# Gate and up of two pairs of chunks by seven block products, in the dense feed-forward layers of a four-layer forward pass

### Which function is being tuned?

```python
S, D, FF = 256, 1024, 2816

def swiglu(x, wg, wu, wd):                      # first block, layer 0
    return (silu(x @ wg) * (x @ wu)) @ wd

def swiglu_2(x, w_gu, w_down):                  # second block, twice in each layer
    gate, up = jnp.split(x @ w_gu, 2, axis=-1)
    return (silu(gate) * up) @ w_down

for l in range(2):
    h = h + 0.5 * rmsnorm(swiglu_2(rmsnorm(h, ffn1_pre_g[l]), ffn1_w_gu[l], ffn1_w_down[l]), ffn1_post_g[l])
    h = h + mixer(h, l)                         # three attention branches, gated
    h = h + 0.5 * rmsnorm(swiglu_2(rmsnorm(h, ffn2_pre_g[l]), ffn2_w_gu[l], ffn2_w_down[l]), ffn2_post_g[l])
```

### Which lines change?

In chunks 3 and 4, and again in 7 and 8, gate and up are made as one product of a matrix of 2 by 2 blocks: two row tiles by two halves of the features on one side, two halves of the features by two chunks on the other. The form with seven block products is used: some factors are sums of blocks. Sums of the activations are made once for each layer (`sides`); sums of the weights are made in place in the raw slots by VectorE (`sum_in`), and each of the seven weight factors is split into high and low (`block_high`, `block_low`), four of them into slots that an earlier factor held. Four results are copied out of PSUM (`keep`) and joined there (`joined_*`). TensorE runs the seven products together; then follow the down products of the two chunks before the next gate and up. The walk over the chunks is written out in place of a loop.

```diff
+PAIRED = (3, 7)
...
+        def block_of(tile, slot, deep):
+            return tile[:, slot, :].rearrange("p (g c) -> p g c", g=2)[:, :, 1024 * deep:1024 * (deep + 1)]
+        kept_1 = pT[:, 1, :, :].rearrange("p t k -> p (t k)")
+        kept_5 = sc[:, 0, :, :].rearrange("p t k -> p (t k)")
+        kept_6 = sc[:, 1, :, :].rearrange("p t k -> p (t k)")
+        kept_7 = qkT[:, 0, :]
...
-                for r in range(2):
-                    both(a_side, b_side, Chunk(0, r), e, r + 1, e, r)
-                with eng.Fori(0, (N_FCH - 5) // 2) as i:
-                    for r in range(2):
-                        both(a_side, b_side, Chunk(i, 2 + r), e, i * 2 + (r + 3), e, i * 2 + (r + 2))
-                for j in range(N_FCH - 3, N_FCH - 1):
-                    both(a_side, b_side, Chunk(0, j), e, j + 1, e, j)
+                for j in range(N_FCH - 1):
+                    if j + 1 in PAIRED:
+                        paired(Chunk(0, j + 1), e, j + 1)
+                    elif j not in PAIRED:
+                        both(a_side, b_side, Chunk(0, j), e, j + 1, e, j)
...
-                    expert(0, 0, 0, True)
+                    for j in range(N_FCH - 2):
+                        c = Chunk(0, j)
+                        if j in PAIRED:
+                            side_b(c, 0, j)
+                            side_a(c, 0, j + 2)
+                        else:
+                            both(c, 0, j, 0, j + 2)
+                    n["a"] = a0 + N_FCH
+                    for j in range(N_FCH - 2, N_FCH):
+                        if ahead:
+                            ahead(j - N_FCH + 2)
+                        side_b(Chunk(0, j), 0, j)
...
+                def product(bank, high, low, slot, deep, start=False):
+                    wh = hi_a[:, slot, :].rearrange("p (g k n) -> p g k n", g=2, k=KD)
+                    wl = lo_a[:, slot, :].rearrange("p (g k n) -> p g k n", g=2, k=KD)
+                    for kk in range(4):
+                        k = 4 * deep + kk
+                        mm = split3(bank, high(kk), low(kk), wh[:, :, k, :], wl[:, :, k, :], start and kk == 0, kk == 3)
+                    mm.then_inc(s_product, 1)
+                def of_tile(tt, deep):
+                    ts = slice(tt * P, (tt + 1) * P)
+                    return lambda kk: uT_hi[:, 4 * deep + kk, ts], lambda kk: uT_lo[:, 4 * deep + kk, ts]
+                def of_sides(which):
+                    return (lambda kk: mixed(0, which)[:, kk * P:(kk + 1) * P],
+                            lambda kk: mixed(1, which)[:, kk * P:(kk + 1) * P])
+                def paired(c, e, j):
+                    own, other = (a0 + j) % 2, (a0 + j + 1) % 2
+                    done, kept = n["blocklo"], n["kept"]
+                    first, second, third = pp[:, 1, :], pp[:, 0, :], tp[:, (g0 + j + 1) % 2, :]
+                    pe.wait_ge(s_ppv, 2 * j + ppv0)
+                    pe.wait_ge(s_blocklo, done + 1)
+                    product(first, *of_tile(0, 0), own, 0, True)
+                    pe.wait_ge(s_blocklo, done + 2)
+                    pe.wait_ge(s_sidelo, n["ffn"] + 1)
+                    product(second, *of_sides(0), own, 1, True)
+                    pe.wait_ge(s_blocklo, done + 3)
+                    pe.wait_ge(s_kept, kept + 1)
+                    product(first, *of_sides(1), other, 0)
+                    pe.wait_ge(s_blocklo, done + 5)
+                    pe.wait_ge(s_kept, kept + 2)
+                    product(second, *of_sides(3), own, 0)
+                    pe.wait_ge(s_kept, kept + 3)
+                    product(first, *of_sides(2), other, 1)
+                    pe.wait_ge(s_blocklo, done + 6)
+                    pe.wait_ge(s_tlo, lo0 + j)
+                    product(third, *of_tile(0, 1), own, 1, True)
+                    pe.wait_ge(s_blocklo, done + 7)
+                    pe.wait_ge(s_kept, kept + 4)
+                    product(first, *of_tile(1, 1), other, 0)
+                    pe.sem_inc(s_pp, 4)
+                    n["blocklo"] += 7
+                    n["kept"] += 4
+                    before = Chunk(0, j - 1)
+                    enter(before)
+                    for kk in range(2):
+                        for tt in range(TT):
+                            mm = part(before, kk, tt, e, j - 1)
+                        if kk == 0:
+                            turn(c)
+                    mm.then_inc(s_bused, 1)
+                    turn(c.next(), True)
+                    down(c, e, j).then_inc(s_bused, 1)
...
+                def block_high(slot, deep, raw_slot, raw_deep):
+                    nc.scalar.activation(block_of(hi_a, slot, deep), block_of(raw_a, raw_slot, raw_deep), ACT.Copy) \
+                      .then_inc(s_blockhi, 1)
+                def sum_high(slot, deep, raw_slot, raw_deep, count):
+                    act.wait_ge(s_sum_in, n["sums"] + count)
+                    block_high(slot, deep, raw_slot, raw_deep)
+                def sides_high():
+                    act.wait_ge(s_sides, n["ffn"] + 1)
+                    for which in range(4):
+                        nc.scalar.activation(mixed(0, which), (qkT[:, 0, :], kept_6, kept_5, qkT[:, 1, :])[which],
+                                             ACT.Copy).then_inc(s_sidehi, 1)
+                def keep(dst, bank, count):
+                    act.wait_ge(s_product, n["product"] + count)
+                    nc.scalar.activation(dst, pp[:, bank, :], ACT.Copy).then_inc(s_kept, 1)
+                def joined_silu(src, tt, count, minus):
+                    act.wait_ge(s_joined, n["joined"] + count)
+                    scale = ((pre_minus if minus else pre_rstd)[:, tt:tt + 1] if scaled else -1.0 if minus else 1.0)
+                    nc.scalar.activation(src[:, 0:FCH], src[:, 0:FCH], ACT.Silu, scale=scale).then_inc(s_ppa, 1)
+                def before_pair(c, j):
+                    own, other = (a1 + j) % 2, (a1 + j + 1) % 2
+                    silu(c)
+                    act.wait_ge(s_al[own], base[own] + 32 * ((j - 2) // 2 + 1))
+                    act.wait_ge(s_al[other], base[other] + 32 * ((j - 1) // 2 + 1))
+                    block_high(own, 0, other, 0)
+                    if j == PAIRED[0]:
+                        sides_high()
+                    down_side(c)
+                    sum_high(own, 1, other, 0, 1)
+                def beside_pair(c, j):
+                    own, other = (a1 + j) % 2, (a1 + j + 1) % 2
+                    silu(c)
+                    sum_high(other, 0, other, 0, 3)
+                    sum_high(other, 1, own, 0, 2)
+                    down_side(c)
+                def paired(c, e, j):
+                    own, other = (a1 + j) % 2, (a1 + j + 1) % 2
+                    behind = c.next()
+                    beside_pair(Chunk(0, j - 1), j)
+                    keep(kept_1, 1, 1)
+                    block_high(own, 0, own, 1)
+                    keep(kept_5, 0, 2)
+                    block_high(own, 1, other, 1)
+                    keep(kept_6, 1, 3)
+                    sum_high(other, 0, other, 1, 4)
+                    joined_silu(kept_6, 0, 1, True)
+                    keep(kept_7, 1, 5)
+                    joined_silu(kept_7, 1, 2, True)
+                    joined_silu(kept_1, 0, 3, False)
+                    act.wait_ge(s_bused, c.at(bu0 - 1))
+                    hi_rows(c, hi_c if (b0 - 1 + j) % 2 else hi_b)
+                    act.wait_ge(s_product, n["product"] + 7)
+                    nc.scalar.activation(rows[:, 1, 0:FCH], pp[:, 1, 0:FCH], ACT.Silu,
+                                         scale=pre_rstd[:, 1:2] if scaled else 1.0).then_inc(s_ppa, 1)
+                    n["sums"] += 4
+                    n["product"] += 7
+                    n["joined"] += 3
+                    act.sem_inc(s_ahalf, 2)
+                    act.sem_inc(s_ahi, 2)
+                    hi_hidden(c)
+                    hi_next(c, 0)
+                    hi_hidden(behind)
+                    act.wait_ge(s_bused, behind.at(bu0 - 1))
+                    hi_rows(behind, hi_c if (b0 - 1 + j + 1) % 2 else hi_b)
+                    hi_next(c, 1)
+                    for p in range(2):
+                        hi_next(behind, p)
...
+                    if experts == 1 and isinstance(j, int) and j + 2 in PAIRED:
+                        before_pair(c, j + 2)
+                        return
+                    if experts == 1 and isinstance(j, int) and j + 1 in PAIRED:
+                        return
...
+                def block_low(slot, deep, raw_slot, raw_deep, dead=False):
+                    n["block"] += 1
+                    dve.wait_ge(s_blockhi, n["block"])
+                    nc.vector.tensor_tensor(block_of(lo_a, slot, deep), block_of(raw_a, raw_slot, raw_deep),
+                                            block_of(hi_a, slot, deep).bitcast(F32), ALU.subtract) \
+                      .then_inc(s_blocklo, 1)
+                    if dead:
```

(136 more changed lines are left out.)

### What does the profiler show before the change?

One profiled execution on the slowest core, in us unless ns is written; L12 is line 12 of the kernel. 1 busy time (PEld: TensorE's weight loads), 2 busy tenths in 40 slices (PEclk: granted clock), 3 DMA queues, 4 the chain that ended last, 5 costly groups with the idle time before them and its releaser, 6 DMA issues.

```text
span 2506.6 us, 32416 instructions
## 1 busy us (share of the span) xinstructions
PE 2466.8 (98%) x11829; PEld 2027.4 (81%) x11829; DVE 1766.2 (70%) x1750; ACT 1401.3 (56%) x1524; POOL 249.8 (10%) x317
## 2 busy tenths in 40 slices
PE   9999999999999999999999999999999999999998
PEld 7778877888888888888788788778888888888887
DVE  5854558899999989999755566875465566778544
ACT  5544445677777777777544455544444445554533
POOL 3100022000000000000240121000014110300000
PEclk9999999999999999999999999999999999999999
DMA  7455453999999999999675444355548634335541
GB/s 276 168 203 198 152 140 138 385 389 355 371 368 365 373 363 366 377 359 362 219 247 199 158 170 158 136 206 206 195 164 254 220 142 182 147 144 202 201 184 67
DMA packets 89577, 595.83 MB, mean 238 GB/s; under 512 B 11616, under 2 KB 11760, under 8 KB 22016
## 3 DMA queue, kind: packets, MB, share of 16 engines
q1 hardware_dynamic: 77760, 558.99, 58.7%
q0 software_dynamic: 11712, 35.43, 5.3%
HBM read 588.09 MB, written 6.29 MB: 237 GB/s over the span
## 4 chain that ended last, share of the span: by engine, by line
PE 86%; DVE 8%; ACT 3%; issue 2%; DMA 1%; POOL 1%; DVEq 0%; POOLq 0%; SPq 0%; ACTq 0%
PE pp L676 12%; PE pp L678 12%; PE pp L677 12%; PE pp L899 6%; PE pp L895 6%; PE pp L903 6%; PE acc L678 4%; PE acc L676 4%; PE acc L677 4%; PE acc L981 3%; PE acc L987 3%; PE acc L975 3%; DVE lo_a L2903 2%; PE tp L941 2%; PE tp L688 1%
## 5 line engine op out<-in xcount | busy, mean ns | idle before, releaser
L2367 DVE TENSOR_TENSOR lo_a<-raw_a,hi_a 128x2048 fp32r<-128x2048 f32 x282 | 648.3, 2299 | 121.6 <-ACT hi_a L1727 120.8
L676 PE MATMUL pp<-hi_a,uT_hi 128*128 128x512 f32 (+1 forms) x1444 | 575.4, 398 | 4.3 <-DVE rows L2380 1.4
L678 PE MATMUL pp<-hi_a,uT_lo 128*128 128x512 f32 (+1 forms) x1444 | 560.7, 388 | 0.0
L677 PE MATMUL pp<-lo_a,uT_hi 128*128 128x512 f32 (+1 forms) x1444 | 559.1, 387 | 0.0
L1727 ACT ACTIVATE hi_a<-raw_a 128x2048 fp32r<-128x2048 f32 x282 | 538.3, 1910 | 15.2 <-DMA raw_a<-in_moe_gu 14.0
L676 PEld LDWEIGHTS pp<-hi_a,uT_hi 128*128 128x128 f32 x1444 | 271.4, 188 | 60.5 <-DVE lo_a L2274 4.5
L678 PEld LDWEIGHTS pp<-hi_a,uT_lo 128*128 128x128 f32 x1444 | 271.1, 188 | 57.7
L677 PEld LDWEIGHTS pp<-lo_a,uT_hi 128*128 128x128 f32 x1444 | 271.9, 188 | 50.7
L1748 ACT ACTIVATE hi_b<-raw_b 128x2048 fp32r<-128x2048 f32 x115 | 220.3, 1916 | 35.9 <-PE acc L987 35.7
L2406 DVE TENSOR_TENSOR lo_c<-raw_b,hi_b 128x2048 fp32r<-128x2048 f32 x87 | 199.2, 2290 | 8.8 <-ACT hi_b L1748 8.0
L1666 ACT ACTIVATE hi_a<-raw_a 128x2048 fp32r<-128x2048 f32 (+1 forms) x104 | 190.9, 1875 | 22.8 <-PE pp L678 13.9
(11 more groups left out here) (324 smaller groups left out, 3574.3 us busy)
## 6 DMA issues: line engine op xcount, KB each, us to landing
raw_a<-in_moe_gu SPq DMA_DIRECT2D x176, 1024.0 KB, 7.1
raw_b<-in_moe_wd SPq DMA_DIRECT2D x88, 1024.0 KB, 7.2
raw_a<-in_ffn_w_gu SPq DMA_DIRECT2D x88, 1024.0 KB, 6.6
raw_a<-in_w_in SPq DMA_DIRECT2D x70, 1024.0 KB, 6.8
raw_b<-in_ffn_w_down SPq DMA_DIRECT2D x44, 1024.0 KB, 4.7
raw_a<-in_ffn_gu SPq DMA_DIRECT2D x22, 1024.0 KB, 6.5
raw_a<-in_w_out SPq DMA_DIRECT2D x16, 1024.0 KB, 5.9
raw_a<-in_w_branch SPq DMA_DIRECT2D x12, 1024.0 KB, 6.2
```

The source lines that it names most:

```text
L676: nc.tensor.matmul(out_ap, l_hi, r_hi, start=start, stop=False, skip_group_check=True)
L677: nc.tensor.matmul(out_ap, l_hi, r_lo, start=False, stop=False, skip_group_check=True)
L678: return nc.tensor.matmul(out_ap, l_lo, r_hi, start=False, stop=stop, skip_group_check=True)
L2367: ins = nc.vector.tensor_tensor(lo_a[:, slot, cs], raw_a[:, slot, cs], hi_a[:, slot, cs].bitcast(F32), ALU.subtract)
```

### What were the times without the change?

| | |
|---|---|
| time, median of 3 runs | 2512.2 us (2509.35 to 2513.54) |
| profiled execution: time, span | 2508.39 us, 2506.6 us |
| granted TensorE clock, mean over the span | 0.999 |
| busy share PE, PEld, DVE, ACT, POOL | 98%, 81%, 70%, 56%, 10% |
| chain that ended last | PE 86%, DVE 8%, ACT 3% |

### What was expected?

TensorE was taken to bound the dense layers. The terms -27 + 55 + 30 + 25 gave +83 us, overlaps counted against it and the clock for it: 2595 us predicted, range 2555 to 2640, slower at 0.91.

### Did it help?

The edit cost 5.1% of the run time.

With the change the kernel takes 2637.7 us (median of 4 runs, 2634.5 to 2644.9), against 2510.8 us before on the same chip: a ratio of 1.0508, 95% interval 1.0493 to 1.0522, or 127 us more. The profiled execution has a span of 2632.7 us and a mean granted TensorE clock of 0.979, where before had 2506.6 us and 0.999.

A forecast was written before the change was run, and what follows sets the result against it.

The forecast's parts named there:

- The gain: In each of ten pairs, one of eight block products (12 matmuls) left out saves TensorE 2.75 us, 27 us in all.
- The wait behind a pair: After each pair TensorE waits some 5.5 us for the next chunk while late down rows are split; ten times, 55 us.
- The waits inside a pair and before the first: Fourth and seventh products wait for reused slots, 30 us; down split behind activation sums in layers' first pairs, 25 us.
- The clock: After idling the granted clock fell to 0.72 over 6 us, so the gaps may cost a little more; not sized.
- VectorE's price: Per pair, seven splits instead of four and four sums, 2.3 us each: 16 us more for VectorE, mostly beside TensorE.

### Why was the prediction right?

**The main cause.** Each dense layer's pairs make TensorE wait for splits of weights, 111.2 us in all, against 27.5 us of matmuls left out; with 43.0 us that TensorE's matmuls take longer, for the low clock behind the waits, that makes the 127 us (111.2 + 43.0 - 27.5 = 126.7). The pairs make all of it: with the walk written out and no pairs the kernel took 2512.5 us. The largest part, 69.7 us, is an order of work: with the next chunk split ahead of the late down rows, and nothing else changed, the kernel took 2568.0 us in place of 2637.7 us. The rest is mostly VectorE's weight sums: with the down rows put first as well it took 2554.2 us, and with the four sums of a pair cut to a sixteenth as well, which leaves most of the sums out and so does not compute the layer, 2498.1 us, less than the 2511 us before. Whether a sum costs by its length in VectorE's queue or as a link ahead of ScalarE's split stays open.

**The gain.** Ten products of 12 matmuls were to take off 27 us. The trace has exactly 120 matmuls fewer, and with the sums cut to a sixteenth the kernel was 14.2 us below the one before: about half of the gain reaches the end once most of the waits are gone.

**The wait behind a pair.** It was forecast as 5.5 us, ten times: a transfer released late, one high split, two subtractions, against one turn and one down product of TensorE. The trace has 56.6 us in ten waits, and with the next chunk split ahead of the late down rows all ten went, while the other waits grew by 8.1 us. This was the one term read from a chain of durations with no guess in it.

**The waits inside a pair and before the first.** They were estimated at 30 and 25 us and came out as 16.1 and 38.5 us; that their sum is right, with both parts wrong, is luck. Inside the pairs the place was right: the seventh product waits in all ten pairs (14.1 us), the fourth in two (2.0 us). Before the first pair the reason holds in part only. The sums of the activations were said to stand ahead of the down split and to cost about 5 us. They do stand ahead of it, but the timelines of ScalarE and VectorE in the changed kernel show what else does:

```profile
1278.34 1.92 ACT L1862 ACTIVATE hi_a<-raw_a 128x2048 fp32r<-128x2048 f32 x1 [10.06 <-DMA raw_a<-in_ffn_w_gu]
```
```profile
1276.40 0.69 DVE L2629 SCALAR_TENSOR_TENSOR qkT<-sc,qkT 128x512 f32<-128x512 f32 x1
1280.29 2.29 DVE L2598 TENSOR_TENSOR lo_a<-raw_a,hi_a 128x2048 fp32r<-128x2048 f32 x1 [3.20 <-ACT hi_a L1862]
1282.50 2.29 DVE L2607 TENSOR_TENSOR raw_a<-raw_a 128x2048 f32<-128x2048 f32 x1
1284.71 1.76 DVE L2638 TENSOR_TENSOR mixed_rows<-qkT,mixed_rows 128x512 fp32r<-128x512 f32 x1
1286.39 1.28 DVE L2638 TENSOR_TENSOR mixed_rows<-sc,mixed_rows 128x512 fp32r<-128x512 f32 x2
1287.59 0.68 DVE L2638 TENSOR_TENSOR mixed_rows<-qkT,mixed_rows 128x512 fp32r<-128x512 f32 x1
1288.19 2.28 DVE L2607 TENSOR_TENSOR raw_a<-raw_a 128x2048 f32<-128x2048 f32 x1
1290.39 0.68 DVE L2579 TENSOR_TENSOR hT_lo<-tp,hT_hi 128x512 fp32r<-128x512 f32 x1
1291.00 3.96 DVE L2591 TENSOR_TENSOR lo_b<-raw_b,hi_b 128x2048 fp32r<-128x2048 f32 x1
```

The sums of the activations (up to L2629) end and VectorE idles for 3.2 us, until the second chunk of the pair has landed and ScalarE has split its first block. So the sums themselves delay nothing. Then come a block split (L2598), a weight sum (L2607), the low parts of the activation sums (L2638, 3.5 us from the first start to the next operation), a second weight sum, and the down split (L2591) behind them. In all five layers the order is this one. Putting the down split ahead saved 13.8 us and left 26.6 us of waits one step further on; with most of the weight sums left out these fell to 4.0 us.

**The clock.** The sum had the waits at 110 us, and they are 111.2 us; what it put as a little was the clock, and this is the term that was mis-sized. TensorE's busy time is 43.0 us above what the fewer matmuls need, and the mean clock of 0.979 stands for an estimated (1 - 0.979) x 2632.7 / 0.5 = 110 us at the 1.2 GHz level. This is why the time lies at the upper end of the range (2555 to 2640) and not at 2595 us; two of the four runs, 2640.4 and 2644.9 us, lie above it. That the 43.0 us belong to the clock is borne out by the runs with the same number of matmuls: at a mean clock of 0.989 (the next chunk first), 0.992 (the down rows first as well) and 0.994 (the sums cut short) TensorE's busy time is 23.3, 20.4 and 12.4 us above that need. What the low clock adds to the time of the kernel is less: with TensorE kept busy in the waits the clock rose to 0.993 and 12.9 us came back, since in a stretch that VectorE sets, slower matmuls only fill what would be waiting. The Trainium skill, "TensorE: Matmul & The Clock Gate", section "HAM oscillation — how this bites in real kernels", describes this pattern, short bursts between waits with the clock falling in each, and counts the cost as half of the low time; an estimate by it would be 55 us here. The 12.9 us do not reach that, also because TensorE worked in only about 74 of the 110 us and about a third of the low time was left in that run.

**VectorE's price.** A sum or a split of a 128x2048 block was put at 2.3 us; the 40 sums took 2.37 us in the mean (2.28 us in the median) and the 70 splits of weight blocks 2.29 us. So the cost of a saved product could be read beforehand: three more splits and four sums, 16 us of VectorE for 2.75 us of TensorE. The Trainium skill, "VectorE: DVE Perf Modes", section "Why `tensor_tensor` can't do 2×_2P or 4×", says that an operation with two tensors cannot use these two faster modes. The trace has the one price for sums and splits, which fits; it does not show the mode.

### What carries over to other kernels?

A product saved by sums of blocks is paid on the engine that makes the sums and the splits, and whether that is hidden is decided at the edges of the new group, where a queue that runs in order puts work that waits for a late transfer ahead of work that is ready. Regroup the matmuls and a release that hung on the old order (here the load of the down rows, freed by a down product) can come too late: follow each one to the wait that it ends. To learn whether a wait is order or amount, swap the order first: if the wait goes, it was order; if it turns up at the next step, amount is the next suspect, and cutting the work short shows what it costs.

### What was not expected of the hardware?

- Some of VectorE's two-tensor operations were stretched while GpSimd worked: a split that usually takes 2.29 us took 3.96 us at 1291.00, with GpSimd's addition of 1.27 us at 1291.53 beside it. The two longest of the five waits before a first pair, 10.4 and 8.9 us, lie where GpSimd had such additions; the other three, 5.9 to 7.2 us, lie where it had none. That the one is the cause of the other was not tried.
- Some 63 us of transpositions in the waits, which brought the clock from 0.979 to 0.993, gave back 12.9 us only.
